# A two-layer streaming trunk on eight cores: how h is turned at the seams between sub-layers

## The chip, the cores and the metric

The kernel runs on the eight cores of one Trainium2 chip. Each core does the same program on its own 128 frames; the cores exchange nothing. The metric is the device time in microseconds of the slowest core, as the median of several executions.

## The reference

Two layers, each of three sub-layers with a norm ahead and a norm behind:

```python
def _layer(h, ...):
    h = h + 0.5 * _rmsnorm(_swiglu(_rmsnorm(h, g[0]), f1g, f1u, f1d), g[1])
    m, ... = _mixer(_rmsnorm(h, g[2]), ...)        # pool, windowed attention, conv, gates
    h = h + _rmsnorm(m, g[3])
    h = h + 0.5 * _rmsnorm(_swiglu(_rmsnorm(h, g[4]), f2g, f2u, f2d), g[5])
    return h, ...
```

The width is 1024, the feed-forward width 2816. All is float32. What is computed is h of 512 prompt frames and 128 sample frames, with the new states of pool, conv and attention.

## The kernel before

**Work on a core.** A core holds h as 128 frames by 1024. Seven cores take overlapping windows of the prompt, one takes the samples. The first feed-forward and the first mixer also need 64 frames ahead of the window, the "halo", held as hh (64 by 1024). So there are six stages (feed-forward, mixer, feed-forward, twice), with numbers p = 0 to 5, and five seams between them. Every matmul of a weight is made of three passes on values split in two parts: x_hi with w_hi, x_lo with w_hi (line 359), and x_hi with w_lo (line 365). The halo takes its own passes (line 374) in the first two stages.

**Weights.** SyncE's queue streams 186 chunks of 1 MB (128 by 2048 elements) into eleven buffers `raw` (line 247); chunk c waits until TensorE has used chunk c - 11. ScalarE makes w_hi of each (`his`, line 749), VectorE w_lo = raw - w_hi, in place of raw (`los`, line 1007). Both are written by hand into the engines' programs: `his(upto)` and `los(upto)` make all chunks not yet made below that number, and what follows in the program waits behind them.

**A seam.** `y_stat` (ScalarE, from line 793) takes the sum of squares of the stage's two banks of output; `add_y` (VectorE, from line 1051) multiplies each bank by the gain row (`y_gain`, line 1062), takes the reciprocal of the root, and updates h in four pairs of 128-column tiles (line 1068), signalling `h_ready` after each. TensorE first runs ten matmuls that nothing reads (`keep_warm`, line 383) and then transposes h (`turn_h`, line 409), two tiles to a bank, each pair behind its `h_ready`. ScalarE makes x_hi of each tile by the norm's gain (line 770), VectorE x_lo (line 1026). The first chunk of the next stage is done in two parts, all tiles with x_hi first, then all with x_lo (`seam`, given by `new_x`). Ahead of `add_y`, VectorE has made w_lo of two chunks of the next stage where the old one is a feed-forward, of one where it is a mixer (`SEAM_LO`); `los(c0 + 2)` makes the second one behind x_lo.

**The halo at the first seam.** `add_yh` (from line 1070) does the same for hh on VectorE: the sum y_h (line 1074), the product with the gain row (line 1076), hh (line 1079); `los(c0 + C_CX + 2)` behind it makes w_lo of the third and fourth chunk; then xgh (line 1032) and the low part of x_halo (line 1039). TensorE transposes hh (line 418) between the third and fourth chunk, and starts the halo passes of the four chunks when x_halo is ready.

**GpSimd** issues the small transfers, among them the gain row of the next stage (`gain`, line 268), which at the first seam waits for hh as it reads the old row.

## Time and profile before

| | us |
|---|---|
| median of 3 runs | 703.86 (703.77 to 704.47) |
| the profiled execution | 700.5 |
| its span, core 7 (slowest) | 698.1 (the page's first line has 697.9) |
| spans of the eight cores | 695.7 to 698.1 |
| TensorE busy (matmuls) | 674.2, 97% of the span |
| TensorE loading weights | 543.4, 78% |
| VectorE busy | 545.0, 78% |
| ScalarE busy | 479.5, 69% |
| GpSimd busy | 25.3, 4% |
| read from memory | 204.95 MB, 296 GB/s over the span |

The seams lie at about 174, 290, 387, 484 and 594 us; the last stage ends at 692 us. "Busy" of TensorE includes the ten matmuls that nothing reads. Matmuls overlap in the records, so the start of one load to the start of the next is the better measure of their pace.

### The profile page before, as it was taken

Reading aid. Unit: us, or ns where it says so; the run is one execution under the profiler, and the core shown is the slowest. Engines: PE = TensorE matmul, PEld = TensorE weight load, DVE = VectorE, ACT = ScalarE, POOL = GpSimd, SP = SyncE. Lnnn points to the kernel's source line nnn. Section 1 sums busy time; section 2 is a strip of 40 time slices with the busy share of each in tenths; the row PEclk is TensorE's granted clock in tenths of the full one; section 3 lists DMA queues with packets and bytes.
Section 4 is the critical chain, followed back from the end, with each engine's and each line's share of the span. In section 5 each row is a group of like instructions: output and inputs, shape, how many; then the busy total and the mean of one; then the engine's idle time right before and its main releaser. Section 6 shows DMA issues by size and latency. Waiting matters only on the chain.

```text
span 697.9 us, 8444 instructions; the slowest of 8 cores (695.7 to 698.1 us)
## 1 busy us (share of the span) xinstructions
PE 674.2 (97%) x3395; PEld 543.4 (78%) x3395; DVE 545.0 (78%) x466; ACT 479.5 (69%) x493; POOL 25.3 (4%) x49
## 2 busy tenths in 40 slices
PE   7999999999999999999999999997988999999996
PEld 5888889887777777788888788885865777788885
DVE  4677667544797669999898799877667689999984
ACT  5965555344776486897777887666666696887762
POOL 1303000000000000000000000000000000000000
PEclk9999999999999999999999999999899999999999
DMA  8999998666599869999999999999999999999960
GB/s 249 357 298 313 317 334 281 227 234 217 159 302 315 268 216 271 322 323 335 342 338 332 315 332 338 335 339 330 320 336 320 339 331 319 293 339 342 334 210 30
DMA packets 30118, 206.81 MB, mean 296 GB/s; under 512 B 3792, under 2 KB 3952, under 8 KB 6000
## 3 DMA queue, kind: packets, MB, share of 16 engines
q1 hardware_dynamic: 27584, 196.46, 84.4%
q0 software_dynamic: 2496, 9.82, 5.3%
q8 instruction: 27, 0.44, 0.3%
q14 instruction: 11, 0.09, 0.1%
HBM read 204.95 MB, written 1.54 MB: 296 GB/s over the span
## 4 chain that ended last, share of the span: by engine, by line
PE 79%; DMA 9%; DVE 7%; issue 2%; ACT 1%; SPq 0%; DVEq 0%
PE ps L359 41%; PE ps L365 20%; PE ps L374 10%; DMA raw<-weights 8%; DVE w_lo L1007 3%; PE ps L440 1%; DMA hh<-x_halo 1%; PE ps L611 1%; PE ps L409 1%; PE ps L609 1%; PE ps L383 1%; DVE y_gain L1062 1%; PE ps L644 1%; ACT w_hi L749 1%; PE ps L659 1%
## 5 line engine op out<-in xcount | busy, mean ns | idle before, releaser
L1007 DVE TENSOR_TENSOR w_lo<-raw,w_hi 128x2048 fp32r<-128x2048 f32 x186 | 421.9, 2290 | 86.0 <-ACT w_hi L749 85.6
L749 ACT CAST w_hi<-raw 128x2048 fp32r<-128x2048 f32 x186 | 352.1, 1913 | 108.2 <-PE ps L365 39.4
L359 PE MATMUL ps<-w_hi,x_hi 128*128 128x512 f32 (+1 forms) x576 | 216.8, 392 | 0.5 <-ACT w_hi L749 0.5
L359 PE MATMUL ps<-w_hi,x_lo 128*128 128x512 f32 (+1 forms) x576 | 209.1, 379 | 0.0
L365 PE MATMUL ps<-w_lo,x_hi 128*128 128x512 f32 (+1 forms) x576 | 146.0, 378 | 0.8 <-DVE w_lo L1007 0.8
L359 PEld LDWEIGHTS ps<-w_hi,x_hi 128*128 128x128 f32 x576 | 109.5, 191 | 20.3 <-issue 1.5
L359 PEld LDWEIGHTS ps<-w_hi,x_lo 128*128 128x128 f32 x576 | 110.1, 191 | 18.0
L365 PEld LDWEIGHTS ps<-w_lo,x_hi 128*128 128x128 f32 x576 | 102.5, 189 | 21.4 <-DVE w_lo L1007 2.0
L359 PE MATMUL ps<-w_hi,midt_hi 128*128 128x512 f32 x176 | 69.8, 397 | 0.0
L359 PE MATMUL ps<-w_hi,midt_lo_t 128*128 128x512 f32 x176 | 69.5, 395 | 0.0
L365 PE MATMUL ps<-w_lo,midt_hi 128*128 128x512 f32 x176 | 48.0, 394 | 0.0
L365 PEld LDWEIGHTS ps<-w_lo,midt_hi 128*128 128x128 f32 x176 | 33.2, 188 | 7.8
L359 PEld LDWEIGHTS ps<-w_hi,midt_hi 128*128 128x128 f32 x176 | 33.2, 189 | 7.4
L359 PEld LDWEIGHTS ps<-w_hi,midt_lo_t 128*128 128x128 f32 x176 | 33.2, 188 | 7.4
L374 PE MATMUL ps<-w_hi,x_halo 128*128 128x512 f32 (+1 forms) x112 | 27.9, 374 | 0.0
L374 PE MATMUL ps<-w_lo,x_halo 128*128 128x512 f32 (+1 forms) x112 | 27.9, 374 | 0.0
L374 PEld LDWEIGHTS ps<-w_hi,x_halo 128*128 128x128 f32 x112 | 20.1, 188 | 3.7
L374 PEld LDWEIGHTS ps<-w_lo,x_halo 128*128 128x128 f32 x112 | 20.1, 188 | 3.7
L770 ACT ACTIVATE x_hi<-ps,prm 128x128 fp32r<-128x128 f32 x48 | 13.0, 382 | 12.6 <-PE ps L409 12.6
L1097 DVE TENSOR_TENSOR midt_lo_t<-ps,midt_hi 128x512 fp32r<-128x512 f32 (+1 forms) x24 | 15.5, 644 | 7.4 <-ACT midt_hi L831 7.4
L854 ACT ACTIVATE silu_both<-ps,stat 128x512 f32<-128x512 f32 (+1 forms) x24 | 15.6, 650 | 8.0 <-PE ps L365 7.8
L1125 DVE SCALAR_TENSOR_TENSOR mid_both<-ps,stat,silu_both 128x512 f32<-128x512 f32 (+1 forms) x24 | 16.9, 704 | 5.1 <-PE ps L365 4.4
(192 smaller groups left out, 511.9 us busy)
## 6 DMA issues: line engine op xcount, KB each, us to landing
raw<-weights SPq DMA_DIRECT2D x186, 1024.0 KB, 14.8
g_row<-g_post POOLq DMA_DIRECT2D x6, 512.0 KB, 10.6
sig<-b_gate POOLq DMA_DIRECT2D x2, 1536.0 KB, 13.0
h<-x_main SPq DMA_DIRECT2D x1, 512.0 KB, 4.5
att<-k_ext POOLq DMA_DIRECT2D x4, 128.0 KB, 6.6
vx<-v_ext POOLq DMA_DIRECT2D x2, 256.0 KB, 9.2
o_kvp<-kvp POOLq DMA_DIRECT2D x2, 256.0 KB, 6.7
o_y<-h SPq DMA_DIRECT2D x2, 256.0 KB, 2.1
```

Source lines behind the costliest of these rows:

```text
L359: pe.matmul(out, xs(part, k), column(hi, c, k, cols), start=first and part == 0, stop=False)
L365: mm = pe.matmul(out, xs(0, k), column(lo, c, k, cols), start=False, stop=last)
L374: mm = pe.matmul(out, xs(k), column(part, c, k, cols), start=first and is_hi, stop=last and not is_hi)
L383: pe.matmul(bank(b), tile_of(wide, 0), wide[:, 0:BANK], start=True, stop=True)
L409: t = pe.transpose(bank(b, P, k * P), tile_of(h, 2 * pair + k), ident[:, :])
L440: t = pe.transpose(bank(6, P, i * P), mid[j % 2][:, i * P:(i + 1) * P], ident[:, :])
L749: act.copy(w_hi[c % NHI][:, 0:n], raw[c % NR][:, 0:n]).then_inc(hi_made, 1)
L770: x = act.mul(x_hi[:, k * P:(k + 1) * P], ps[:, b, i * P:(i + 1) * P], g_col(s, k))
L854: act.activation(silu_t[j % 2][:, 0:w], ps[:, 2 * (j % 2), 0:w], ACT.Silu, scale=st(X_IV + s)).then_inc(silu_done, 1)
L1007: dve.tensor_tensor(w_lo[c % NR][:, 0:n], raw[c % NR][:, 0:n], w_hi[c % NHI][:, 0:n].bitcast(F32), ALU.subtract).then_inc(lo_made, 1)
L1097: dve.tensor_tensor(midt_lo_t[:, cols], ps[:, 6, 0:FFN_BLOCKS[j]], midt_hi[:, cols].bitcast(F32), ALU.subtract).then_inc(midt_lo_made, 1)
L1125: dve.scalar_tensor_tensor(mid[j % 2][:, 0:w], ps[:, 2 * (j % 2) + 1, 0:w], st(X_IV + s), silu_t[j % 2][:, 0:w], ALU.mult, ALU.mult).then_ ...
```

## The change

- `turn_h` now transposes only tiles 0 to 3, each into a bank of its own (6, 7, 2, 3), each with a signal. Tiles 4 to 7 are transposed by `turn_rest` into the four quarters of bank 1, with one signal for all four. In the first stage it follows at once; at the seams it is called between the x_hi part and the x_lo part of the first chunk.
- ScalarE signals each x_hi tile. It waits for the transposes of tiles 0 to 3 one by one, for the rest together. VectorE makes x_lo of tile k (0 to 3) when x_hi of k is made, and of tiles 4 to 7 when x_hi of all eight is.
- `keep_warm` runs eight matmuls instead of ten.
- In `add_y` the second bank's gain is made in two halves: the first ahead of the reciprocal and the first two updates, the second behind them and ahead of the last two.
- At the first seam GpSimd makes the product of y_h and the gain row; VectorE makes w_lo of the third chunk between y_h and the rest of hh.

```diff
--- before.py
+++ after.py
@@ -73,7 +73,7 @@
 AHEAD, MID_LO = 4, 3
 SEAM_LO = {"ffn": 2, "mix": 1}
 
-WARM, FIRST_WARM = 10, (6, 6)
+WARM, FIRST_WARM = 8, (6, 6)
 
 
 S_EXT, S_MAIN, S_HALO, S_W = 0, P, 2 * P, 2 * P + H
@@ -182,6 +182,7 @@
         hh_turned, xgh_made, xh_hi_made, xh_lo_made = sem("hh_turned"), sem("xgh_made"), sem("xh_hi_made"), sem("xh_lo_made")
         h_root, inv_made, hh_root, invh_made = sem("h_root"), sem("inv_made"), sem("hh_root"), sem("invh_made")
         y_root, h_ready = sem("y_root"), sem("h_ready")
+        yh_gained = sem("yh_gained")
         y_low, y_sum, yh_root, hh_ready = sem("y_low"), sem("y_sum"), sem("yh_root"), sem("hh_ready")
         g_in = sem("g_in")
 
@@ -219,7 +220,8 @@
 
         SEAMS = len(PHASES)
 
-        X_BANKS, XH_BANK = (6, 7, 2, 3), (4, 3)
+        X_PLACE = [(6, 0), (7, 0), (2, 0), (3, 0)] + [(1, i * P) for i in range(4)]
+        XH_BANK, TURNS = (4, 3), 5
 
         PAIRS = KD // 2
         CONSTS, CACHED, COPIES = 16, 3, 5
@@ -332,7 +334,9 @@
                             cached(1)
                         pool.wait_ge(h_ready, PAIRS * (p + 1))
                         if p == 0:
-                            pool.wait_ge(hh_ready, 1)
+                            pool.wait_ge(y_sum, 1)
+                            pool.tensor_tensor(low_y[0:H, :], y_h[0:H, :], g_row[0:H, :], ALU.mult).then_inc(yh_gained, 1)
+                            pool.wait_ge(yh_gained, 1)
                         gain(p + 1)
                 pool.wait_ge(stored, 16 * (1 + 2 * DEPTH))
 
@@ -398,16 +402,22 @@
                 def turn_h(s):
                     if s:
                         keep_warm(WARM)
-                    for pair, b in enumerate(X_BANKS):
-
-                        if s == 0:
-                            pe.wait_ge(x_in, 16)
-                            pe.wait_ge(ident_loaded, 16)
-                        else:
-                            pe.wait_ge(h_ready, PAIRS * (s - 1) + pair + 1)
-                        for k in range(2):
-                            t = pe.transpose(bank(b, P, k * P), tile_of(h, 2 * pair + k), ident[:, :])
-                        t.then_inc(h_turned, 1)
+                    if s == 0:
+                        pe.wait_ge(x_in, 16)
+                        pe.wait_ge(ident_loaded, 16)
+                    for k in range(KQ):
+                        if s and k % 2 == 0:
+                            pe.wait_ge(h_ready, PAIRS * (s - 1) + k // 2 + 1)
+                        b, at = X_PLACE[k]
+                        pe.transpose(bank(b, P, at), tile_of(h, k), ident[:, :]).then_inc(h_turned, 1)
+
+                def turn_rest(s):
+                    for k in range(KQ, KD):
+                        if s and k % 2 == 0:
+                            pe.wait_ge(h_ready, PAIRS * (s - 1) + k // 2 + 1)
+                        b, at = X_PLACE[k]
+                        t = pe.transpose(bank(b, P, at), tile_of(h, k), ident[:, :])
+                    t.then_inc(h_turned, 1)
 
                 def turn_hh(s):
                     if s == 0:
@@ -420,13 +430,17 @@
 
                 def new_x(s, k0):
 
-                    return lambda part, k: (pe.wait_ge(x_lo_made, KD * s + k0 + k + 1) if part
-                                            else pe.wait_ge(x_hi_made, PAIRS * s + (k0 + k) // 2 + 1))
+                    def seam(part, k):
+                        if s and part and k0 + k == 0:
+                            turn_rest(s)
+                        pe.wait_ge((x_hi_made, x_lo_made)[part], KD * s + k0 + k + 1)
+                    return seam
 
                 def ffn(f, p):
                     c0, s, halo = PHASE0[p], p, f == 0
                     turn_h(s)
                     if halo:
+                        turn_rest(s)
                         keep_warm(FIRST_WARM[1], midt_hi, 5)
                         turn_hh(s)
 
@@ -763,12 +777,10 @@
 
                 def x_tiles(s):
 
-                    for pair, b in enumerate(X_BANKS):
-                        act.wait_ge(h_turned, PAIRS * s + pair + 1)
-                        for i in range(2):
-                            k = 2 * pair + i
-                            x = act.mul(x_hi[:, k * P:(k + 1) * P], ps[:, b, i * P:(i + 1) * P], g_col(s, k))
-                        x.then_inc(x_hi_made, 1)
+                    for k, (b, at) in enumerate(X_PLACE):
+                        if k <= KQ:
+                            act.wait_ge(h_turned, TURNS * s + k + 1)
+                        act.mul(x_hi[:, k * P:(k + 1) * P], ps[:, b, at:at + P], g_col(s, k)).then_inc(x_hi_made, 1)
 
                 def xh_tiles(s):
                     act.wait_ge(xgh_made, s + 1)
@@ -1022,8 +1034,10 @@
                         dve.wait_ge(prm_in, 16)
                     for k in range(KD):
                         cols, g = slice(k * P, (k + 1) * P), PC_G + s * KD + k
-                        dve.wait_ge(x_hi_made, PAIRS * s + k // 2 + 1)
-                        dve.scalar_tensor_tensor(x_lo[:, cols], ps[:, X_BANKS[k // 2], (k % 2) * P:(k % 2 + 1) * P], prm[:, g:g + 1],
+                        b, at = X_PLACE[k]
+                        if k <= KQ:
+                            dve.wait_ge(x_hi_made, KD * s + (k + 1 if k < KQ else KD))
+                        dve.scalar_tensor_tensor(x_lo[:, cols], ps[:, b, at:at + P], prm[:, g:g + 1],
                                                  x_hi[:, cols].bitcast(F32), ALU.mult, ALU.subtract).then_inc(x_lo_made, 1)
 
                 def xh_gain(s):
@@ -1053,27 +1067,35 @@
                     b = 0 if ffn else 4
                     los(c_end + SEAM_LO[PHASES[p]])
                     dve.wait_ge(g_in, 16 * (p + 1))
-                    for half in range(2):
-                        cols = slice(half * BANK, (half + 1) * BANK)
-
-                        dve.wait_ge((y0_square, y1_square)[half], p + 1)
-                        if half == 0:
-                            dve.tensor_tensor(st(Y_MS + p), st(Y_MS + p), (eps4 if ffn else eps1)[:, :], ALU.add).then_inc(y0_eps, 1)
-                        y = dve.tensor_tensor(y_gain[:, cols], ps[:, b + half, :], g_row[:, cols], ALU.mult)
-                    own(y)
+
+                    def gain(bank, lo, hi):
+                        cols = slice(bank * BANK + lo, bank * BANK + hi)
+                        return dve.tensor_tensor(y_gain[:, cols], ps[:, b + bank, lo:hi], g_row[:, cols], ALU.mult)
+
+                    def update(pair):
+                        cols = slice(2 * pair * P, 2 * (pair + 1) * P)
+                        dve.scalar_tensor_tensor(h[:, cols], y_gain[:, cols], st(Y_IV + p), h[:, cols], ALU.mult, ALU.add).then_inc(h_ready, 1)
+
+                    dve.wait_ge(y0_square, p + 1)
+                    dve.tensor_tensor(st(Y_MS + p), st(Y_MS + p), (eps4 if ffn else eps1)[:, :], ALU.add).then_inc(y0_eps, 1)
+                    gain(0, 0, BANK)
+                    dve.wait_ge(y1_square, p + 1)
+                    own(gain(1, 0, BANK // 2))
                     dve.wait_ge(y_root, p + 1)
                     own(dve.reciprocal(st(Y_IV + p), st(Y_RT + p)))
-                    for pair in range(PAIRS):
-                        cols = slice(2 * pair * P, 2 * (pair + 1) * P)
-                        dve.scalar_tensor_tensor(h[:, cols], y_gain[:, cols], st(Y_IV + p), h[:, cols], ALU.mult, ALU.add).then_inc(h_ready, 1)
+                    update(0)
+                    update(1)
+                    own(gain(1, BANK // 2, BANK))
+                    update(2)
+                    update(3)
 
                 def add_yh():
 
                     dve.wait_ge(y_low, 1)
                     y = ps[0:H, 4:6, :].rearrange("p b n -> p (b n)")
                     dve.tensor_tensor(y_h[0:H, :], y, low_y[0:H, :], ALU.add).then_inc(y_sum, 1)
-                    dve.wait_ge(y_sum, 1)
-                    own(dve.tensor_tensor(low_y[0:H, :], y_h[0:H, :], g_row[0:H, :], ALU.mult))
+                    los(PHASE0[1] + C_CX + 1)
+                    dve.wait_ge(yh_gained, 1)
                     dve.wait_ge(yh_root, 1)
                     own(dve.reciprocal(st(YH + 2, H), st(YH + 1, H)))
                     dve.scalar_tensor_tensor(hh[0:H, :], low_y[0:H, :], st(YH + 2, H), hh[0:H, :], ALU.mult, ALU.add).then_inc(hh_ready, 1)
```

## Rows read from the trace of the kernel before

**Rows 1.** Stretches, core 7: PE, PEld, DVE, ACT, POOL; clock, DMA share, GB/s
```profile
250.00:260.00 10.00, 10.00 (x85) 8.09 (x83) 7.91 (x7) 7.97 (x15) 0.00 (x0) 1.00 0.66 206
270.00:275.00 5.00, 4.45 (x20) 3.31 (x19) 4.90 (x7) 2.27 (x2) 0.00 (x0) 1.00 1.01 284
395.00:480.00 85.00, 85.00 (x407) 70.93 (x406) 74.54 (x42) 64.11 (x45) 0.00 (x0) 1.00 1.00 332
480.00:500.00 20.00, 15.99 (x63) 12.64 (x62) 14.72 (x22) 14.50 (x23) 1.06 (x2) 0.83 1.00 318
500.00:580.00 80.00, 76.81 (x478) 58.45 (x477) 61.53 (x59) 54.94 (x65) 1.10 (x2) 0.96 1.00 334
```

**Rows 2.** Timeline, fourth seam, core 7: start, us, engine, line, operation, [idle before]
```profile
491.15 1.57 PEld L409 LDWEIGHTS ps<-ident,h 128*128 128x128 f32 x8 [4.43 <-DVE h L1068]
...
492.70 1.40 PEld L359 LDWEIGHTS ps<-w_hi,x_hi 128*128 128x128 f32 x4
```

**Rows 3.** Chain that ended last, from 478 us: start us, us, what
```profile
479.29 36.01 DMA raw<-weights
```

**Rows 4.** Waits of PE from 498 to 560 us, core 7: total, times, longest
```profile
PE ps L544 <- ACT q_rows L908: 2.6, 1, 2.6
```

**Rows 5.** Timeline at the fifth seam, core 7
```profile
594.38 2.23 PEld L383 LDWEIGHTS ps<-x_hi 128*128 128x128 f32 x10
...
595.17 1.28 DVE L1062 TENSOR_TENSOR y_gain<-ps,g_row 128x512 f32<-128x512 f32 x2
...
596.68 1.67 DVE L1068 SCALAR_TENSOR_TENSOR h<-y_gain,stat,h 128x256 f32<-128x256 f32 x4
597.22 0.20 PEld L409 LDWEIGHTS ps<-ident,h 128*128 128x128 f32 x2 [0.61 <-DVE h L1068]
...
597.70 2.19 ACT L770 ACTIVATE x_hi<-ps,prm 128x128 fp32r<-128x128 f32 x8 [1.87 <-PE ps L409]
...
598.36 2.17 DVE L1026 SCALAR_TENSOR_TENSOR x_lo<-ps,prm,x_hi 128x128 fp32r<-128x128 f32 x8
...
598.58 0.76 PEld L359 LDWEIGHTS ps<-w_hi,x_hi 128*128 128x128 f32 x4
...
600.45 2.28 DVE L1007 TENSOR_TENSOR w_lo<-raw,w_hi 128x2048 fp32r<-128x2048 f32 x1
...
603.03 0.87 PEld L365 LDWEIGHTS ps<-w_lo,x_hi 128*128 128x128 f32 x4
```

**Rows 6.** Groups of instructions by form, DVE, core 7: busy us, mean ns
```profile
L1103 DVE TENSOR_TENSOR midt_halo<-ps,midt_halo 128x256 fp32r<-128x256 f32 x5 | 2.1, 415 | 0.0
```

**Rows 7.** Timeline behind the first seam, core 7
```profile
179.82 1.20 DVE L1074 TENSOR_TENSOR y_h<-ps,low_y 64x1024 f32<-64x1024 f32 x1
...
182.84 1.28 DVE L1079 SCALAR_TENSOR_TENSOR hh<-low_y,stat,hh 64x1024 f32<-64x1024 f32 x1
...
184.04 4.48 DVE L1007 TENSOR_TENSOR w_lo<-raw,w_hi 128x2048 fp32r<-128x2048 f32 x2
...
186.37 0.76 PEld L365 LDWEIGHTS ps<-w_lo,x_hi 128*128 128x128 f32 x4 [1.26 <-DVE w_lo L1007]
...
189.81 0.69 DVE L1039 TENSOR_TENSOR x_halo<-xgh,x_halo 128x512 fp32r<-128x512 f32 x1 [0.69 <-ACT x_halo L775]
...
190.79 0.87 PEld L374 LDWEIGHTS ps<-w_hi,x_halo 128*128 128x128 f32 x4
```

**Rows 8.** Timeline in the first stage, core 7
```profile
68.21 2.29 DVE L1007 TENSOR_TENSOR w_lo<-raw,w_hi 128x2048 fp32r<-128x2048 f32 x1 [1.06 <-ACT w_hi L749]
...
69.14 2.50 POOL L309 COPY att<-ident 8x512 f32<-8x512 f32 x2
...
71.10 2.68 DVE L1007 TENSOR_TENSOR w_lo<-raw,w_hi 128x2048 fp32r<-128x2048 f32 x1 [0.59 <-ACT w_hi L749]
```

**Rows 9.** Timeline in the first stage, core 3, POOL
```profile
65.71 1.28 POOL L309 COPY att<-ident 8x512 f32<-8x512 f32 x2
```

**Rows 10.** Timeline at the fourth seam, core 0
```profile
488.96 0.20 PEld L409 LDWEIGHTS ps<-ident,h 128*128 128x128 f32 x2 [2.76 <-DVE h L1068]
```

## The prediction

> **What bounds the kernel now.** I read the core spans first (695.7 to 698.1 us, no die apart), then the busy time by stretch, then the timeline of each of the five seams between sub-layers, then the chain. Over the whole span TensorE is 97% busy, which suggests that every microsecond taken from a seam is a microsecond of the result. The stretches say otherwise [rows 1]. At 250 to 260 us the DMA engines are 0.66 busy: there the weights wait for buffers, so for TensorE. From about 270 us on they are 1.00 busy at some 333 GB/s, and stay so past 580 us. In that time TensorE needs 2.7 us for a chunk of 1 MB (five passes of four matmuls from 598.58 to 603.03, so 0.89 a pass and three passes a chunk [rows 5]) and the transfers 3.15 us (1.049 MB by 333 GB/s), so the stock of landed chunks shrinks through two feed-forward stages, and at the fourth seam it is gone: TensorE waits 4.43 us for h [rows 2], and its clock falls to 0.83 of full in that stretch [rows 1]. The chain puts 36.01 us from 479.29 us on down to the weights [rows 3], and TensorE waits once more, 2.6 us, just behind [rows 4]. All eight cores show this. So I split the span in three. **Up to 270 us** a microsecond at the first seam moves everything behind it, the weight stream too. **From 270 to 518 us** the stream sets the time, and what the second, third and fourth seams gain or lose in TensorE is given back in that wait, up to the 2.6 us. **From 518 us** TensorE is the bound again (its gaps are small and DMA is ahead of it), so the fifth seam and the end count in full.
>
> **The fifth seam, step by step** [rows 5]. Now: filler matmuls from 594.38, y_gain twice (1.28 us, so the second starts 0.60 after the first), updates of h from 596.68 at a pitch of 0.40, transposes from 597.22 behind 0.61 us of idleness, x_hi from 597.70 at a pitch of 0.26, x_lo from 598.36, the first matmul at 598.58.
> The second gain is halved ahead of the reciprocal: a product of 256 columns takes 0.42 us [rows 6] against 0.68, so h starts 0.27 earlier, at 596.41, and the transposes at 596.95. Two fillers less (2.23 us by ten, 0.45 us) end at 596.2 and save nothing by themselves, since TensorE waits for h anyway; its idleness goes from 0.61 to 0.8 us.
> x_hi of tile 0 now follows its own transpose by 0.38 us (it was 0.48 from the first of a pair), so 597.33; it takes 0.38, and the first matmul starts at 597.75, 0.83 us earlier. The four matmuls follow ScalarE's pitch of 0.26 rather than their own 0.23 (0.1 us), and four transposes stand between them and the second part (0.4 us). That part starts at 599.15 against 599.38. Up to here the seam has gained 0.25 us. The chunk's w_lo was made long before, so the second chunk would begin at 600.97.
> What is late next is VectorE. Its x_lo of tiles 4 to 7 now waits until x_hi of all eight is made, and these wait for the late transposes: last transpose 599.05, x_hi of tile 4 at 599.43, of tile 7 at 600.21, made at 600.60; x_lo of tiles 4 to 7 from 600.62 to 601.66. Now x_lo is done at 600.44. Behind x_lo, on the same engine, stands w_lo of the second chunk, 2.28 us: it starts at 600.45 and ends at 602.73, and TensorE takes it up at 603.03, so only 0.3 us is spare. It moves by 1.21 us to 601.66 and ends at 603.94. TensorE would want it at 602.79, and waits 1.16 us. The third pass of that chunk starts at 603.95 instead of 603.03: **0.9 us lost**. The stage behind is all TensorE. Bounds: 0.25 us gained if the wait for all eight costs nothing, 1.2 us lost if the rest of the queue behind it is as tight.
> The second seam, also mixer to feed-forward, is the same to 0.1 us, and loses the same; it lies in the stretch of the weights, so it costs nothing. At the third both w_lo are made ahead; the two seams out of the stream count nothing either way.
>
> **The first seam** [rows 7]. The feed-forward seam gains the same 0.25 us for TensorE, and there too x_lo ends 1.2 us later, so y_h, right behind it on VectorE, moves from 179.82 to 181.04 and ends at 182.26. Then the order changes. Before: product 1.22, hh, then w_lo of the third chunk (for which TensorE waited 1.26 us, to 186.37), w_lo of the fourth. Now: w_lo of the third at once, 2.24 us to 184.50; GpSimd makes the product meanwhile; then hh, then w_lo of the fourth. TensorE reaches w_lo of the third at 184.9 and that wait goes.
> GpSimd's product has no row. Nearest are two copies of 512 elements with one input, 1.28 us together on core 3 [rows 9], 0.64 each. For 1024 elements that is 1.28 us with one input and 2.56 with two read in turn. I take 2.0, since the fixed part isn't doubled.
> Can it run beside w_lo? On core 7 the same two copies take 2.50 us: the first is issued at 69.14, in the middle of a w_lo that ends at 70.50, and the w_lo issued at 71.10 takes 2.68 instead of 2.29 [rows 8]. On core 3, where no w_lo meets them, neither is stretched. So a w_lo and a GpSimd operation that reads the same memory exclude each other. This is what the Trainium skill, SBUF — State Buffer, "Who interferes with whom", says of a VectorE instruction with two SBUF inputs against a GpSimd one that reads SBUF: the first holds the port for its whole length. The trace agrees. For the product's length the GPSIMD Engine Reference, section 3.1 (Elementwise), has 4497 ns for 2048 elements; half of that, 2.25 us as an estimate, would make the loss below 1.7 us.
> VectorE issues w_lo right behind y_h, GpSimd has to see a semaphore first, so the product starts at 184.50 and ends at 186.50. Reciprocal and hh follow at 186.70 (now 182.84). w_lo of the fourth chunk starts 1.20 later, 187.90, to 190.15; xgh, ScalarE's cast and the low part of x_halo take 1.31 us to the start of the last and 0.69 for it: 192.15. Now that ends at 190.50, and TensorE starts its halo passes at 190.79. It would start them at 192.2: **1.4 us lost**. Bounds from the product's two ends: 0.7 and 2.0. TensorE meanwhile is idle from about 185.8 to 188.0, then again for 0.7. On core 0 a gap of 2.76 us before the transposes was followed by the lower clock [rows 10]; four passes of loads then take 1.40 us instead of 0.77 [rows 2, 5], and a chunk some 1.2 to 1.8 us more. I take the clock as staying, 2.2 being under 2.76, and keep 1.2 for the range. The g_row transfer, queued on GpSimd behind the product, is wanted 90 us later.
>
> **The end.** The last update waits for the last quarter of the gain: two updates, 0.40 for the quarter with its wait, and the last of h comes 0.2 us later, with its store behind it.
>
> **Sum** against the profiled execution: span 698.1 us, 700.5 with what lies around it. 1.4 + 0.9 + 0.2 = 2.5 us, so 703.0. The median of the runs is 703.86, and the same on it gives **706.4 us**.
>
> **Rivals.**
> (a) The product is hidden: GpSimd works beside w_lo, or is fast. Then hh starts near 184.7, and the halo passes at about 190.5, 0.3 us early. With 0.9 and 0.2: 704.7 us. Rows 8 speak against it; for it, that those copies touch 8 partitions in another shape than the product's 64.
> (b) The wait for w_lo at the fifth seam doesn't appear, the late x_lo being made in time. Then that seam gives 0.25 to 0.45 us, the first seam may lose 1.4 all the same: 705.1; with (a) too, 703.4.
> (c) Faster: w_lo of the third chunk was the real limit of the first seam, its 1.26 us come back with the 0.4 us of the turn, and the fifth seam gives 0.45: about 2 us, 702.0. It decides if w_lo of the second chunk is made by 602.8 and hh by about 185; rows 5 and 8 speak against both.
> (d) The gap at the first seam brings the clock down: 1.2 to 1.8 us more, 707.6 to 708.2. It decides from a gap of between 2.2 and 2.76 us on.
> (e) The change doesn't do what it says, as TensorE isn't the bound of the stream stretch: then all seams count, the second loses 0.9 more and the third and fourth give 0.25 each: 706.8.
>
> **How the numbers follow.** Forecast with its own bounds, (e) among them: 0.50. (d): 0.17. (a): 0.13. (b): 0.10. (c): 0.10. The range leaves out most of (c) and the far end of (d): 703.7 to 708.4 us. About 0.2%, 1.4 us, is what a measurement of this kernel can tell from no change. Slower by more: the forecast, (d), and a little of the rest, 0.70. Within: (a) and most of (b), 0.20. Faster: 0.10.
>
> **What would show it.** At the first seam: GpSimd's product starting when w_lo ends, or stretched over it; TensorE waiting some 2 us for hh; halo passes from about 192 instead of 190.8. At the second and fifth: x_lo in two groups of four with a gap, and a wait of about 1.1 us of TensorE for w_lo of the second chunk. At the fourth: TensorE still waiting for the stream. Wrong would be a first halo pass before 191, no wait for w_lo in the fifth seam, or a span behind 518 us that is shorter than now.

## The result: slower by 3 us, and the profile after

The changed kernel takes 706.59 us (median of five runs, 705.92 to 708.01), the kernel before, on the same chip, 703.77 (703.31 to 704.47). The ratio is 1.0042, 95% interval 1.0027 to 1.0056, so 1.9 to 3.9 us are lost, most likely 3.0. The forecast was 706.4, with 703.7 to 708.4 around it. In some executions of any kernel the cores of a die show a lower granted clock and take some per cent longer; these are left out of all medians, intervals and distances here.

The page of the kernel after: span, busiest engine, the granted clock in 40 slices, the chain by engine.

```profile
span 703.8 us, 8429 instructions; the slowest of 8 cores (698.9 to 703.8 us)
...
PE 674.1 (96%) x3385; PEld 542.3 (77%) x3385; DVE 544.4 (77%) x471; ACT 480.0 (68%) x493; POOL 29.6 (4%) x50
...
PEclk8999999999999999999999999999899999999998
...
PE 76%; DMA 9%; DVE 9%; issue 2%; ACT 2%; POOL 1%; SPq 0%; DVEq 0%; ACTq 0%; POOLq 0%
```

GpSimd is in the chain now, with 1%: the 4.3 us of the new product. The two profiled spans, 698.1 and 703.8 us, differ by twice the timed difference: the profiled execution of before lies 3.3 us under its median, and when the weights arrive varies from one execution to the next. So the accounts below go by distances, taken on all eight cores from a seam's first filler (the first of the matmuls of `keep_warm`). Those of the first and fifth seam repeat to 0.05 us from core to core, except where said; those that span the stretch of the weights vary by 1 us and more.

| distance, mean of 8 cores, us | before | after | difference |
|---|---|---|---|
| first seam: first filler to first halo pass | 16.79 | 18.94 | +2.15 |
| second seam: first filler to w_lo pass of the second chunk | 8.65 | 9.68 | +1.03 |
| second seam's first filler to the third's | 97.52 | 98.45 | +0.93 |
| third seam: first filler to w_lo pass of the third chunk (core 3) | 11.15 | 11.57 | +0.42 |
| third seam's first filler to the fourth's | 97.39 | 97.68 | +0.29 |
| fourth seam: TensorE's idleness ahead of the transposes | 4.19 | 4.19 | 0 |
| fifth seam: first filler to w_lo pass of the second chunk | 8.65 | 9.67 | +1.02 |
| fifth seam's first filler to the last square of y | 98.43 | 99.39 | +0.96 |
| last square of y to the end of the span | 5.38 | 5.54 | +0.16 |

The row of the fourth seam isn't what the forecast says: had TensorE's wait there taken up the 1.2 us that the second and third seam lose, it would be that much shorter. What can be said of this comes further down.

**The first seam.** Timeline of core 4 of the kernel after; columns are start us, length us, engine, line, operation, count, and in brackets the engine's idle time before it and what ended it. It answers to [rows 7].

```profile
173.19 1.82 PEld L387 LDWEIGHTS ps<-x_hi 128*128 128x128 f32 x8
...
179.25 1.13 DVE L1040 SCALAR_TENSOR_TENSOR x_lo<-ps,prm,x_hi 128x128 fp32r<-128x128 f32 x4 [1.08 <-ACT x_hi L783]
...
180.29 1.20 DVE L1096 TENSOR_TENSOR y_h<-ps,low_y 64x1024 f32<-64x1024 f32 x1
...
181.43 2.27 DVE L1019 TENSOR_TENSOR w_lo<-raw,w_hi 128x2048 fp32r<-128x2048 f32 x1
...
181.65 4.29 POOL L338 TENSOR_TENSOR low_y<-y_h,g_row 64x1024 f32<-64x1024 f32 x1 [6.96 <-DVE y_h L1096]
...
185.97 0.16 DVE L1100 RECIPROCAL stat<-stat 64x1 f32<-64x1 f32 x1 [2.27 <-POOL low_y L338]
186.17 1.28 DVE L1101 SCALAR_TENSOR_TENSOR hh<-low_y,stat,hh 64x1024 f32<-64x1024 f32 x1
...
187.37 2.28 DVE L1019 TENSOR_TENSOR w_lo<-raw,w_hi 128x2048 fp32r<-128x2048 f32 x1
187.50 0.57 PEld L428 LDWEIGHTS ps<-ident,hh 64*128 64x128 f32 x8 [2.60 <-DVE hh L1101]
...
188.32 0.33 PEld L363 LDWEIGHTS ps<-w_hi,x_lo 128*128 128x128 f32 x1
...
190.93 0.69 DVE L1053 TENSOR_TENSOR x_halo<-xgh,x_halo 128x512 fp32r<-128x512 f32 x1 [0.69 <-ACT x_halo L787]
...
192.32 0.87 PEld L378 LDWEIGHTS ps<-w_hi,x_halo 128*128 128x128 f32 x4
```

Read it from the top. y_h starts 7.10 us behind the first filler; before, on core 7, it was 5.84 (first filler at 173.98 there). w_lo follows at once and ends at 183.70. The product on GpSimd is issued at 181.65 and ends at 185.94: its 4.29 us are 2.05 beside w_lo and 2.24 behind it. VectorE stands idle for 2.27 us, TensorE for 2.60. Then the loads take 0.33 us each instead of 0.19: TensorE's clock has fallen to the lower level (it is 0.57 of full in the mean from 188 to 192 us). x_halo is ready at 191.62, 18.43 us behind the filler (before 190.50, 16.52), and TensorE takes it up 0.70 later still. On cores 5 and 6, behind the same gap, the clock stays up, TensorE waits 0.95 us for x_halo, and the halo pass comes at 18.50; on the six others, where it falls, at 18.83 to 19.18. Core 5, same view:

```profile
191.94 0.77 PEld L378 LDWEIGHTS ps<-w_hi,x_halo 128*128 128x128 f32 x4 [0.95 <-DVE x_halo L1053]
```

**The fifth seam**, same view and core; it answers to [rows 5].

```profile
598.85 1.77 PEld L387 LDWEIGHTS ps<-x_hi 128*128 128x128 f32 x8
...
601.42 0.20 PEld L412 LDWEIGHTS ps<-ident,h 128*128 128x128 f32 x2 [0.80 <-DVE h L1077]
...
602.27 0.90 PEld L363 LDWEIGHTS ps<-w_hi,x_hi 128*128 128x128 f32 x4 [0.25 <-issue]
...
603.96 1.14 ACT L783 ACTIVATE x_hi<-ps,prm 128x128 fp32r<-128x128 f32 x4 [1.03 <-PE ps L419]
...
605.14 1.13 DVE L1040 SCALAR_TENSOR_TENSOR x_lo<-ps,prm,x_hi 128x128 fp32r<-128x128 f32 x4 [1.09 <-ACT x_hi L783]
...
606.18 2.28 DVE L1019 TENSOR_TENSOR w_lo<-raw,w_hi 128x2048 fp32r<-128x2048 f32 x1
...
608.52 0.77 PEld L369 LDWEIGHTS ps<-w_lo,x_hi 128*128 128x128 f32 x4 [1.36 <-DVE w_lo L1019]
```

The first matmul of the new x comes 3.42 us behind the filler, where it was 4.20: the turn in two halves gives TensorE its 0.78 us. The second half of x_lo waits 1.09 us for ScalarE, w_lo follows it, and TensorE waits 1.36 us for w_lo. The second seam has the same rows (1.34 us). At the third, where w_lo of two chunks was made ahead, it is the third chunk, and ScalarE is late as well, having made x_hi in two halves. Core 3, same view, before (first filler at 386.37, no wait) and after (388.42):

```profile
397.52 0.87 PEld L365 LDWEIGHTS ps<-w_lo,x_hi 128*128 128x128 f32 x4
```

```profile
397.66 0.19 PEld L363 LDWEIGHTS ps<-w_hi,x_hi 128*128 128x128 f32 x1 [0.25 <-ACT w_hi L763]
...
399.99 0.76 PEld L369 LDWEIGHTS ps<-w_lo,x_hi 128*128 128x128 f32 x4 [0.64 <-DVE w_lo L1019]
```

**The fourth seam**, core 4, answers to [rows 2]; below it two lines of the chain (start us, us, what), which answer to [rows 3].

```profile
493.71 0.72 PEld L412 LDWEIGHTS ps<-ident,h 128*128 128x128 f32 x4 [4.71 <-DVE h L1077]
```

```profile
462.29 25.39 DMA raw<-weights
...
500.05 28.82 DMA raw<-weights
```

The weights still set the time there, before and behind the fourth seam.

### The profile page after: what moved, and what is told of

Same layout as the page of the kernel before. It is cut to its first block, busy times and chain, and to the rows that moved or that the text cites. A ratio compares the mean times of both kernels' runs of the same rounds, so it can differ in the third digit from the quotient of the medians.

```text
span 703.8 us, 8429 instructions; the slowest of 8 cores (698.9 to 703.8 us)
## 1 busy us (share of the span) xinstructions
PE 674.1 (96%) x3385; PEld 542.3 (77%) x3385; DVE 544.4 (77%) x471; ACT 480.0 (68%) x493; POOL 29.6 (4%) x50
## 4 chain that ended last, share of the span: by engine, by line
PE 76%; DMA 9%; DVE 9%; issue 2%; ACT 2%; POOL 1%; SPq 0%; DVEq 0%; ACTq 0%; POOLq 0%
PE ps L363 39%; PE ps L369 19%; PE ps L378 10%; DMA raw<-weights 8%; DVE w_lo L1019 4%; DMA hh<-x_halo 2%; PE ps L454 1%; PE ps L625 1%; PE ps L623 1%; DVE y_gain L1073 1%; PE ps L412 1%; ACT x_hi L783 1%; POOL low_y L338 1%; PE ps L658 1%; ACT w_hi L763 1%
## 5 line engine op out<-in xcount | busy, mean ns | idle before, releaser
L1040 DVE SCALAR_TENSOR_TENSOR x_lo<-ps,prm,x_hi 128x128 fp32r<-128x128 f32 x48 | 13.5, 343 | 14.4 <-ACT x_hi L783 14.4
```

Of the source, the lines that this page charges most:

```text
L1040: dve.scalar_tensor_tensor(x_lo[:, cols], ps[:, b, at:at + P], prm[:, g:g + 1], x_hi[:, cols].bitcast(F32), ALU.mult, ALU.subtract).then_i ...
```

## Experiments

The theory (A) is that of the forecast: in the first seam the late x_lo and the product behind w_lo, in the fifth the late w_lo, at the end the last quarter; the second to fourth seams in the shadow of the weights. Rivals, by the letters of the expectations: (B) the weights set the time at the ends as well, and take up what is lost there; (C) every seam counts alike; (D) the two fillers that were taken away carry the loss, by the clock; (E) the loss is all GpSimd's; (F) the engine of the product doesn't matter. One more, (G): the clock carries the first seam's loss. Differences from the kernel before are to runs on the same chip. The experiments ran on three chips; the kernel before took 704.1 us on the first (late_first, late_second, late_fifth, after_warm10), 698.7 on each of the others. On these TensorE waited 0.4 to 1.7 us at the fourth seam instead of 4 to 5.

### A known delay in each seam

Twenty more fillers, 4.4 us of TensorE, in one seam of the kernel before. The edit for the first seam; the others name 2, 3 or 5. late_second_b is late_second once more on another chip, beside late_third.

```diff
                     if s:
-                        keep_warm(WARM)
+                        keep_warm(WARM + (20 if s == 1 else 0))
```

> Kernel before with 20 more filler matmuls ahead of the transposes of the first seam only: 20 by 0.227 us is 4.5 us, less about 0.35 us of idleness there, so TensorE is 4.2 us later from there on. Theory A (up to 270 us TensorE leads and the weight stream follows it): the whole span moves by some 4 us, 703.8 to about 707.9. Rival B (the stream is the bound of the whole middle, so what is lost early is caught up by the transfers): 704 to 705.

> The same 20 filler matmuls in the fifth seam only, 3.9 us later from 598 us on. Theory A and rival C: 707.7, nothing behind 518 us takes it up. If the stream still led there (B), under 705.

> The same 20 filler matmuls in the second seam only, where TensorE is idle for 0.6 us, so 3.9 us later from 294 us on. Theory A (from 270 to 518 us the weight stream sets the time, and TensorE's wait of 4.4 us at the fourth seam takes it up): 703.8 to 704.6, and that wait shrinks from 4.4 us to about 0.5 on core 7. Rival C (every seam counts alike, as TensorE is 97% busy): 707.7.

> The kernel with 20 more fillers in the second seam once more, on another chip and for its profile. Theory A: from the first filler of the first seam to ScalarE's q_rows in the fifth stage (where the weights set the time) stays what it is in the kernel before on the same chip, and TensorE's idleness at the fourth seam shrinks. It can take up no more than that idleness and the 2.6 us behind it, and the slowest core is one with little of it: the earlier interval, 0.7 to 2.9 us, would be the rest that isn't taken up, 0 to 2 us here. Rival C: the 3.9 us in full.

> The same 20 fillers in the third seam, deep in the stretch in which the transfers are always busy. Theory A: as in the second seam, 0 to 2 us. If what the second seam loses is lost because the stream had only just filled up there, this one loses clearly less. Rival C: 3.9 us.

| kernel | delay in the trace | time against before, 95% interval |
|---|---|---|
| late_first | 4.41 us (halo pass) | 1.0058 [1.0036, 1.0080], +4.1 us |
| late_fifth | 3.97 us (last square) | 1.0051 [1.0029, 1.0073], +3.6 us |
| late_second | (no trace to compare) | 1.0026 [1.0010, 1.0041], +1.8 us |
| late_second_b | 3.94 us (third seam's filler) | 1.0043 [1.0027, 1.0059], +3.0 us |
| late_third | 4.20 us (fourth seam's filler) | 1.0012 [1.0000, 1.0023], +0.8 us |

The split of the span holds at both ends: a delay in the first or the fifth seam counts in full, so (B) falls; one in the third hardly, so (C) falls too. For the second seam the theory fails: 3.9 us there cost 1.8 in one comparison and 3.0 in the other. The stretches behind that seam's fillers show why. Columns: stretch, its us, busy us and instructions of PE, PEld, DVE, ACT, POOL, granted clock, DMA share, GB/s; first late_second_b, core 3 (fillers from 289.66), then late_third, core 3, same chip, where this seam is undisturbed (from 289.60), then the kernel after, core 4 (from 291.08).

```profile
300.00:305.00 5.00, 5.00 (x23) 4.13 (x22) 4.71 (x4) 4.97 (x6) 0.00 (x0) 1.00 0.61 178
305.00:310.00 5.00, 5.00 (x24) 4.13 (x22) 4.19 (x3) 4.97 (x6) 0.00 (x0) 1.00 0.98 274
```

```profile
300.00:305.00 5.00, 5.00 (x24) 4.14 (x23) 5.00 (x3) 4.97 (x6) 0.00 (x0) 1.00 0.96 304
305.00:310.00 5.00, 5.00 (x24) 4.14 (x23) 4.17 (x4) 5.00 (x4) 0.00 (x0) 1.00 1.00 346
```

```profile
300.00:305.00 5.00, 4.24 (x19) 3.50 (x20) 5.00 (x4) 4.98 (x4) 0.00 (x0) 1.00 0.96 249
305.00:310.00 5.00, 5.00 (x24) 4.14 (x23) 4.32 (x3) 4.99 (x6) 0.00 (x0) 1.00 0.99 344
```

Where TensorE is 3.9 us late so soon after the weights have become the bound, buffers come free too late (SyncE's queue, which waits for TensorE ahead of each chunk, has a wait of 10.5 us there, in late_third 6.5 at most), and the DMA engines run dry for some microseconds: 178 GB/s where late_third moves 304. In the mean of the cores, in three stretches of 5 us from 10 us behind the filler on, they move 191, 275 and 299 GB/s against 281, 340 and 350. That is 1.0 MB less, or 3.1 us at 333 GB/s, and it isn't made up: from the first seam's filler to q_rows, which ScalarE makes behind the fourth seam, it is 343.2 us against 339.7 in late_third, though TensorE still waits 1.0 us at the fourth seam. The stream itself is late. At the third seam, 97 us on, a delay brings no such dip; that wait shrinks to its least, 0.35, and the way from the fourth seam's filler to q_rows from 28.9 us (before_halo and late_second_b) to 25.0, which gives back nearly all of the 4.2. The changed kernel's own 1.0 us at the second seam leaves the share at 0.96 to 0.99, and in the same three stretches 272, 340 and 347 GB/s where the kernel before has 267, 342 and 344: too small to starve the queue.

### The fillers

```diff
-WARM, FIRST_WARM = 8, (6, 6)
+WARM, FIRST_WARM = 10, (6, 6)
```

on the kernel after.

> The changed kernel with ten filler matmuls a seam again instead of eight. Theory A: the fillers end while TensorE waits for h in any case, so nothing moves by more than 0.1 us at a seam, and the time is that of the changed kernel, about 706.6. Rival D (two fillers less let the clock fall, and that is the loss): some 1 to 2 us less, 704.6 to 705.6, with the first halo pass at its old distance from the seam.

The ratio is 1.0063 [1.0040, 1.0087]; the first halo pass comes at 19.23 and the w_lo pass where it came without them. Putting the two fillers back gives nothing back: they aren't the cause, and (D) falls.

### Each half of the change alone, on the kernel before

before_turn: the transposes in two halves, the rest as before. before_halo: the product on GpSimd and w_lo ahead of hh, the rest as before.

```diff
@@ before_turn: turn_h in four banks, turn_rest behind the first pass @@
-                    for pair, b in enumerate(X_BANKS):
...
+                def turn_rest(s):
+                    for k in range(KQ, KD):
...
+                        if s and part and k0 + k == 0:
+                            turn_rest(s)
@@ before_halo @@
-                    dve.wait_ge(y_sum, 1)
-                    own(dve.tensor_tensor(low_y[0:H, :], y_h[0:H, :], g_row[0:H, :], ALU.mult))
+                    los(PHASE0[1] + C_CX + 1)
+                    dve.wait_ge(yh_gained, 1)
```

> Kernel before with the change of the transposes alone (four tiles, then four behind the first part, with their signals); ten fillers, gain in one piece, halo's product on VectorE in its old place. Theory A: x_lo of tiles 4 to 7 comes some 1.3 us later, and with it y_h, hh and the halo passes at the first seam (from the first filler to the first halo pass 18.2 us; 16.8 before, 19.1 in the changed kernel) and w_lo of the second chunk at the second and fifth (from the first filler to the third pass of the second chunk 9.9 us; 8.65 before). Together 2.6 us, about 706.9. Rival E (the later transposes are hidden, the loss is all GpSimd's): within 0.5 us of the kernel before.

> Kernel before with the change of the halo alone (product on GpSimd, w_lo of the third chunk ahead of hh). Theory A: GpSimd can't start before that w_lo ends, so product 2.25 us behind it, hh some 2.9 us later than before but one w_lo nearer to the end; the first halo pass 0.4 us later (17.2 us from the first filler against 16.8), the rest as before: 0.4 us, about 704.7. TensorE waits some 1 us for hh, too little for the clock to fall. Rival E (the loss is all GpSimd's): 2 us or more.

before_turn: 1.0049 [1.0029, 1.0069], 3.4 us. The first halo pass comes at 19.65 (18.3 to 21.1 by core), the w_lo pass of the second chunk at 9.95, as expected. The halo pass is 1.4 us later than expected: with w_lo of the third chunk behind both the product and hh, TensorE waits 2.85 us for it, and on six cores its clock falls (on the other two the halo pass comes at 18.3). On core 2, one of these two:

```profile
187.75 0.76 PEld L366 LDWEIGHTS ps<-w_lo,x_hi 128*128 128x128 f32 x4 [2.84 <-DVE w_lo L1016]
```

before_halo: 0.9991 [0.9965, 1.0017], halo pass at 17.39, w_lo pass at 8.65, TensorE's wait for hh 1.2 us. So (E) falls: the turn alone costs at both mixer-to-feed-forward seams, and at the first seam each half costs. With the clock up the turn costs 1.5 us there (0.3 of it since the gain is made in one piece, so that y_h starts at 7.38 and not at 7.11) and the halo's part 0.6; both together, on cores 5 and 6 of the changed kernel, 1.7.

### Where the product is made

after_dve: the kernel after with the product back on VectorE, ahead of w_lo. after_apart: the product on GpSimd, but w_lo of the third chunk behind hh, so that the product runs beside nothing.

```diff
@@ after_dve @@
+                    dve.wait_ge(y_sum, 1)
+                    own(dve.tensor_tensor(low_y[0:H, :], y_h[0:H, :], g_row[0:H, :], ALU.mult))
                     los(PHASE0[1] + C_CX + 1)
-                    dve.wait_ge(yh_gained, 1)
@@ after_apart @@
-                    los(PHASE0[1] + C_CX + 1)
                     dve.wait_ge(yh_gained, 1)
```

> Changed kernel with the halo's product back on VectorE, between y_h and w_lo of the third chunk; all else as changed. Theory A: 1.22 us for the product instead of 2.27 + 2.24 one after the other, hh about 1.1 us earlier, no gap of over 1 us in TensorE and so no slow chunk; first halo pass 17.4 us from the first filler instead of 19.1. 1.7 us less than the changed kernel, about 705. Rival F (the product's engine doesn't matter, as VectorE has the same work ahead of x_halo): as the changed kernel.

> Changed kernel with w_lo of the third chunk back behind hh, product still on GpSimd: no w_lo runs beside the product. Theory A (the two exclude each other): the product's record is 2.3 us instead of 4.3, hh 2 us earlier, and TensorE now waits 3.5 us for w_lo of the third chunk, so the first halo pass is no earlier, 18.7 to 20 us from the first filler. If the product takes 4.3 us here too, it is GpSimd's own pace and nothing excludes anything.

Timeline of after_dve, core 3 (first filler 17.5 us ahead of the last row).

```profile
182.13 1.22 DVE L1095 TENSOR_TENSOR low_y<-y_h,g_row 64x1024 f32<-64x1024 f32 x1
183.38 2.29 DVE L1016 TENSOR_TENSOR w_lo<-raw,w_hi 128x2048 fp32r<-128x2048 f32 x1
...
187.10 0.57 PEld L425 LDWEIGHTS ps<-ident,hh 64*128 64x128 f32 x8 [0.62 <-DVE hh L1099]
...
191.29 0.77 PEld L375 LDWEIGHTS ps<-w_hi,x_halo 128*128 128x128 f32 x4 [0.95 <-DVE x_halo L1050]
```

Timeline of after_apart, core 3 (fillers from 173.07).

```profile
181.53 2.40 POOL L338 TENSOR_TENSOR low_y<-y_h,g_row 64x1024 f32<-64x1024 f32 x1 [6.95 <-DVE y_h L1096]
183.97 0.16 DVE L1099 RECIPROCAL stat<-stat 64x1 f32<-64x1 f32 x1 [2.58 <-POOL low_y L338]
...
187.69 0.83 PEld L369 LDWEIGHTS ps<-w_lo,x_hi 128*128 128x128 f32 x4 [3.81 <-DVE w_lo L1019]
...
193.37 1.61 PEld L369 LDWEIGHTS ps<-w_lo,x_hi 128*128 128x128 f32 x4
...
195.08 0.93 PEld L378 LDWEIGHTS ps<-w_hi,x_halo 128*128 128x128 f32 x4
```

Alone the product takes 2.40 us; issued 0.22 us into a w_lo, 4.29. The stretching is w_lo's doing, and the forecast's rival (a), that GpSimd works beside it, is refuted. With the product on VectorE (1.22 us) the halo pass comes at 17.51 instead of 18.94: GpSimd costs 1.4 us, two thirds of the first seam's loss (0.4 of it by the clock, as shown below), and (F) falls. The time of after_dve is 1.0009 [0.9984, 1.0034] of before, that of the changed kernel 1.0042 [1.0027, 1.0056]; the intervals touch, so it is the trace that shows this. after_apart is the dearest of all, 1.0097 [1.0068, 1.0127], 6.8 us: the halo pass comes at 21.08, later than the 18.7 to 20 expected, since TensorE now waits 3.81 us for w_lo and then runs at the lower clock past 193 (four loads in 1.61 us, where they take 0.87). The order that the change chose, w_lo first, is right if the product has to be on GpSimd.

### The clock

Ten fillers ahead of the transposes of hh in the first seam of the kernel after.

```diff
                     else:
+                        keep_warm(10)
                         pe.wait_ge(hh_ready, 1)
```

> Changed kernel with ten filler matmuls (2.3 us) between the third chunk and the transposes of hh at the first seam, where TensorE is idle for 2.6 us. Theory A: the clock stays up, the fourth chunk takes 2.7 us instead of 4.1, and the halo passes wait for x_halo alone: 18.5 us from the first filler instead of 18.5 to 19.2 (mean 18.9). Some 0.5 us less, which only the trace can show. If the clock falls all the same, 19 us or more.

Timeline of after_fill, core 2 (fillers from 173.69).

```profile
188.03 0.57 PEld L429 LDWEIGHTS ps<-ident,hh 64*128 64x128 f32 x8 [0.35 <-DVE hh L1102]
...
192.21 0.77 PEld L378 LDWEIGHTS ps<-w_hi,x_halo 128*128 128x128 f32 x4 [0.95 <-DVE x_halo L1054]
```

The wait for hh falls to 0.36 us, the loads behind it take 0.19 again, and the halo pass comes at 18.51 to 18.53 on every core, as expected, where cores 5 and 6 of the changed kernel had it. So the clock's share of the first seam's loss is 18.94 − 18.52 = 0.4 us (0.3 to 0.7 on the six cores), and 1.7 us stay; (G) is a part and not the cause. The time, 1.0047 [1.0031, 1.0062], can't show 0.4 us.

### Filling the gaps

If the late x_lo is the cause, then what stands behind it should go into VectorE's gap between its two halves: y_h in the first seam, w_lo of the second chunk in the second and fifth. The product is on VectorE.

```diff
                     for k in range(KD):
+                        if gap and k == KQ:
+                            gap()
...
-                    x_tiles(s)
+                    x_tiles(s, gap=(lambda: los(c0 + 2)) if s in (2, 5) else None)
...
-                    x_tiles(s)
+                    x_tiles(s, gap=sum_yh if halo else None)
```

> Changed kernel, product on VectorE, and VectorE's gap between x_lo of tile 3 and of tile 4 filled: with y_h at the first seam, with w_lo of the second chunk at the second and fifth. Theory A: first halo pass 16.4 us from the first filler (16.8 before, 19.1 changed), third pass of the second chunk 8.8 us (8.65 before, 9.7 changed), end 0.2 us later than before. About 0.1 us less than the kernel before, a difference that only the trace can show. If the gap isn't what delays these steps, the distances stay at 17.4 and 9.7 us.

Timeline of gaps, core 3, first seam and then fifth.

```profile
176.78 1.12 DVE L1039 SCALAR_TENSOR_TENSOR x_lo<-ps,prm,x_hi 128x128 fp32r<-128x128 f32 x4
...
177.82 1.21 DVE L1094 TENSOR_TENSOR y_h<-ps,low_y 64x1024 f32<-64x1024 f32 x1
178.99 1.13 DVE L1039 SCALAR_TENSOR_TENSOR x_lo<-ps,prm,x_hi 128x128 fp32r<-128x128 f32 x4
180.04 1.21 DVE L1099 TENSOR_TENSOR low_y<-y_h,g_row 64x1024 f32<-64x1024 f32 x1
...
597.12 2.28 DVE L1016 TENSOR_TENSOR w_lo<-raw,w_hi 128x2048 fp32r<-128x2048 f32 x1
...
599.71 0.96 PEld L360 LDWEIGHTS ps<-w_hi,x_lo 128*128 128x128 f32 x4 [0.31 <-DVE x_lo L1039]
...
603.79 0.76 PEld L366 LDWEIGHTS ps<-w_lo,x_hi 128*128 128x128 f32 x4 [0.48 <-DVE w_lo L1016]
```

y_h fits the gap to 0.03 us, and the halo pass comes at 16.25, 0.54 earlier than before the change and 2.7 earlier than after it. In the fifth seam w_lo (2.28 us) is longer than the gap (1.1): its pass starts on time, at 8.61, but x_lo and the next w_lo come late, with waits of 0.31 and 0.48. From filler to last square it is 98.82, so 0.57 of the 0.96 come back. By the trace first seam, fifth seam and end now add up to nothing lost (−0.54, +0.39 and +0.13 us). The time, 1.0004 [0.9979, 1.0030] of before, agrees, but is too coarse to tell this kernel from after_dve. No version was shown to beat the kernel before.

## Why the prediction was right, and where not

The total came out 0.2 us from the median, closer than its steps, and that much is luck: the forecast added up 2.5 us, the traces give 3.3 for the same three terms, and the timed loss, 1.9 to 3.9, fits both. By its steps:

**Fifth seam, forecast 0.9, measured 0.96 to 1.02: right, by its own chain.** First matmul of the new x 0.78 us earlier (forecast 0.83), x_lo done 7.42 behind the filler (7.28), w_lo pass at 9.67 (9.57). Rival (b) fell, late_fifth shows that this counts in full, and gaps that the queue behind x_lo is the cause.

**End, forecast 0.2, measured 0.16: right.** The range doesn't leave out the far end of (d), as the forecast says of it: 708.2 lies below 708.4. And the row from 270 to 275 us has 284 GB/s; the 333 hold from later on.

**First seam, forecast 1.4, measured 2.15: the mechanism was right, two terms were too small.** Up to w_lo's end the steps hold to 0.05 us (y_h at 7.10, forecast 7.06; w_lo's end at 10.51, forecast 10.52). Then "I take 2.0, since the fixed part isn't doubled": the product takes 2.24 behind w_lo and 2.40 alone, where twice a copy would be 2.56 [rows 9]. With it x_halo ends at 18.43 (forecast 18.17), so the loss would be 1.7, as after_fill and cores 5 and 6 show. The 2.25 us estimated from the Trainium skill, GPSIMD Engine Reference, section 3.1, and the loss of 1.7 with it, were the better estimate.

The other term is "I take the clock as staying, 2.2 being under 2.76": TensorE's gap in its loads was 2.60, and the clock fell on six cores of eight, among them core 4, the slowest (in after_warm10, behind the same 2.60, on all eight). Rival (d) thus happened. It cost 0.4, at most 0.7, and not its 1.2 to 1.8: these were counted as if TensorE were the bound behind the gap. But with the clock up TensorE waits 0.95 us for x_halo there (cores 5 and 6, and after_fill), and that wait swallowed most of what the slower passes cost: on core 4 they take 4.17 us (188.15 to 192.32), at the full clock 3.55 with that wait and 2.60 without.

That the product and w_lo exclude each other is now shown by the pair 4.29 and 2.40 us; [rows 8] had it of other operations. The Trainium skill, SBUF — State Buffer, "Who interferes with whom", says that a VectorE instruction with two inputs in SBUF contends with a GpSimd one that reads SBUF. The trace agrees: the product got nowhere in the 2.05 us beside w_lo.

**Second to fourth seams, forecast nothing: wrong as a rule, and not settled by the traces for the 1.2 us that these lose in TensorE.** "What the second, third and fourth seams gain or lose in TensorE is given back": late_second_b shows that it isn't where the loss is large and early in that stretch. And at the third seam a gain of 0.25 was expected and 0.3 to 0.4 us are lost: "What is late next is VectorE" left out ScalarE, whose w_hi comes late behind the second half of x_hi.

For the change itself, take the distance from the first seam's first filler to q_rows, behind the fourth seam, less what the halo pass was late by. Where the fourth seam waits 4 to 5 us it is 342.7, 343.7 and 344.1 in three kernels whose second to fourth seams are as before (before, late_fifth, late_first), and 343.9 and 344.8 in two with the change's (after, after_warm10): 0.8 more in the mean, where three kernels alike in this differ by 1.4. On the other chips it is 339.2 as before (before_halo), and 338.9 to 340.4 in five with the turn (after_fill, after_dve, gaps, before_turn, after_apart), in the mean 0.6 more. So the traces leave it open. The times speak for most of it being given back: in the seven kernels that have the turn, the second and third seam lose 0.7 to 1.8 us, and yet the time lost against before is in the mean only 0.1 us above what first seam, fifth seam and end lose in the trace (from 1.2 below in after_dve to 1.4 above in after_apart).

For the comparison itself the sum is 2.15 + 1.0 + 0.2 = 3.3 us without these seams (99.39 and 5.54 against 98.43 and 5.38 are the last two terms) and 4.5 with them; the timed interval, 1.9 to 3.9, goes with the first. The forecast's rival (e), only 0.4 us above it, can't be told from it by the time; that all seams count alike is refuted by late_third.

## What to carry to other kernels

When a step is cut in two so that one engine can start sooner, read the queue of the engine that consumes both halves: in an in-order queue everything behind the second half pays, here y_h and w_lo come 1.3 us later for 0.8 us of TensorE that nobody used. Before a product is sent to GpSimd to run "beside" VectorE, look whether VectorE's next instruction has both inputs in SBUF: then the two run one behind the other, and the slower engine's 2.2 us stand where the faster one's 1.2 stood. And don't take it that a stretch bound by transfers forgives a late compute engine: where the delay stops the transfers themselves, as in late_second_b, it counts. Try it with a known delay.

## What the runs showed of the hardware that was not expected

- The same gap doesn't have the same result on each core. Behind TensorE's 2.60 us at the first seam the granted clock fell on six cores in the kernel after and on eight in after_warm10, behind 2.85 us on six (before_turn), behind 3.8 on eight (after_apart), behind 1.2 (before_halo) on none. These stretches of the kernel after, core 4 and then core 5, show both, in the columns of the stretches above (the granted clock stands third from the end):

```profile
188.00:192.00 4.00, 4.00 (x14) 3.15 (x13) 2.94 (x3) 1.69 (x4) 0.00 (x0) 0.57 0.31 105
```

```profile
188.00:192.00 4.00, 3.48 (x21) 2.56 (x19) 3.20 (x3) 1.46 (x2) 0.00 (x0) 1.00 0.46 135
```

- A blocked GpSimd instruction's record begins when it is issued, so its length holds the wait: 4.29 us for 2.24 of work.
- Chips differ in when the weights arrive: the kernel before takes 703.8 us on the one where its trace was taken, 704.1 on another and 698.7 on two more, and from the first filler to q_rows it is 342.7 us in its trace and 339.2 in before_halo's on one of the last two, the halo's delay taken off. From one execution to the next it varies by about 1 us. A loss in a stretch bound by them is hard to see in one profile.
